# Prompt passes before the sample pass, with weight panels rounded to bf16 inside the DMA

## The edit

The sample pass moves from the first place to the last. The staging path stays in the source under `STAGED`, which is False. GpSimd begins a DMA from the f32 panel straight into the bf16 ring slot. Of each eight panels three are stored as bf16 in pass 0, three in pass 1 and two in pass 2; until then a panel is read as f32 again in every pass. `w_mod` is now 24 panels in the same ring: eight ahead of the first pass, 16 between the short-convolution steps of pass 0. The gate rows are made from one transposed copy by a selecting matmul, in pass 0 after stage D. With the sample pass last, the inputs of the next pass are prepared within each pass (`early`).

```diff
+NMOD = 24
+STAGED = False
-    passes = [Pass(0, "sample", 0, 0)]
-    for seq in range(2):
-        for st in range(4):
-            passes.append(Pass(len(passes), "prompt", seq, st))
+    passes = [Pass(seq * 4 + st, "prompt", seq, st) for seq in range(2) for st in range(4)]
+    passes.append(Pass(8, "sample", 0, 0))
...
+        def kept_in(i):
+            return 0 if STAGED else (0, 0, 1, 1, 1, 2, 2, 2)[i % 8]
+        def source(g):
+            p, key = stream[g]
+            if key[0] == "mod":
+                return wmodp[key[1]], False
+            i = pan_order.index(key)
+            return (wpan[i], p == kept_in(i)) if p <= kept_in(i) else (None, False)
+        def arrived(g):
+            if STAGED and g in f32_at:
+                return casting(g).by(g)
+            if g in f32_at:
+                return cast_l[g % NS].by(g)
+            return ring_l[g % NS].by(g)
+        def early(P):
+            return P.idx > 0 or not STAGED
...
+            def panels(P, *task):     # GpSimd's program
+                for g in range(state["load"], min(task_end[P.idx, task] + NS, len(stream))):
+                    src, keep = source(g)
+                    if not STAGED and src is not None:
+                        if g >= NS:
+                            pool.wait_ge(*mm.by(*pan_until[g - NS]))
+                            if source(g - NS)[1]:
+                                pool.wait_ge(*wbf_s[g % NS].by(g - NS))
+                        pool.dma_start(out=ring[:, g % NS, :], in_=src).then_inc(*cast_l[g % NS].done(g))
+                    state["load"] = g + 1
...
+            def panels(P, *task):     # SyncE's program
+                for g in range(state["load"], min(task_end[P.idx, task] + NS, len(stream))):
+                    state["load"] = g + 1
+                    src, keep = source(g)
...
+                    elif src is None:
+                        store_panels(0)
+                        sp.wait_ge(*mm.by(*pan_until[g - NS]))
+                        if source(g - NS)[1]:
+                            sp.wait_ge(*wbf_s[g % NS].by(g - NS))
+                        i = pan_order.index(stream[g][1])
+                        if stream[g][0] == kept_in(i) + 1:
+                            kept = stream.index((kept_in(i), stream[g][1]))
+                            sp.wait_ge(*wbf_s[kept % NS].by(kept))
+                        sp.dma_start(out=ring[:, g % NS, :], in_=wbf[i]).then_inc(*ring_l[g % NS].done(g))
+                    if keep:
+                        state["pend"].append(g)
+                        store_panels(2)
...
+            def mod_products(part, lo, hi):
+                first, last = ((0, 8), (8, NMOD))[part]
+                if lo == first:
+                    fresh(pe, ("mod", part), mod_w.by("fm", part), part == 1)
+                for i in range(lo, hi):
+                    g, wp = panel(passes[0], ("mod", i))
...
             def C(P, cp):
...
+                if P.idx == 0:
+                    mod_products(1, 8 + cp * 4, 12 + cp * 4)
```

More of the change, by code:

```diff
@@ L336, in build_program @@
         ring_l = [sig(f"panel_loaded{i}", 16) for i in range(NS)]
+        cast_l = [sig(f"panel_cast_loaded{i}", 16) for i in range(NS)]
         x_l = [[sig(f"x_loaded{q}{b}", 16) for b in range(4)] for q in range(2)]
@@ L361, in tensor_program, with panel @@
             state = {"g": 0}
-            def panel(key):
+            def panel(P, key):
                 g = state["g"]
                 state["g"] += 1
-                if g < NPAN:
-                    if len(pan_order) == g:
+                if len(stream) == g:
+                    stream.append((P.idx, key))
+                    if P.idx == 0 and key[0] != "mod":
                         pan_order.append(key)
[L369 to L374, removed]
+                    if source(g)[0] is not None:
+                        f32_at[g] = len(f32_at)
+                assert stream[g] == (P.idx, key)
+                pe.wait_ge(*arrived(g))
@@ L375, in panel, with ended @@
                 return g, ring[:, g % NS, :]
+            def ended(P, *task):
+                task_end[P.idx, task] = state["g"]
             def until(g, *key):
                 pan_until[g] = key
[L380 to L388, removed]
@@ L390, in gate_rows @@
-            def gate_rows(P, npart):
+            def mod_products(part, lo, hi):
[4 more added lines that the diff above has]
+                    g, wp = panel(passes[0], ("mod", i))
+                    for oc in (2 * i, 2 * i + 1):
+                        for kc in range(8):
+                            ins = pe.matmul(ps("mod", part)[:, oc * 4:(oc + 1) * 4], lhsT=wp[:, (oc % 2) * 1024 + kc * 128:(oc % 2) * 1024 + (kc + 1) * 128],
+                                            rhs=cTb[:, kc, :], start=kc == 0, stop=kc == 7)
+                        ins.then_inc(*mm.done("mod", oc))
+                    until(g, "mod", 2 * i + 1)
+                if hi == last and part == 1:
+                    banks.let_go(("mod", part))
+                ended(passes[0], "mod", hi)
@@ new lines, in gate_rows @@
+            def gate_rows(P):
+                npart = 128 if P.prompt else 64
+                pe.wait_ge(*mod_w.by("fm", 1))
+                for which, mi in enumerate((2, 5)):
+                    for half in range(2):
+                        p_ = fresh(pe, ("mt", P.idx, which, half), modT_w.by(P.idx, which, half))
+                        for cc in range(4):
+                            ins = pe.matmul(p_[0:4, cc * 128:(cc + 1) * 128], lhsT=modfm[:, mi * 8 + half * 4 + cc, :], rhs=idf[:], start=True, stop=True)
+                        ins.then_inc(*mm.done("mt", P.idx, which, half))
@@ L393, in gate_rows @@
                         p_ = fresh(pe, ("gtc", P.idx, which, half), gtc_w.by(P.idx, which, half))
[L394 to L397, removed]
+                        pe.wait_ge(*modT_w.by(P.idx, which, half))
+                        pe.matmul(p_[:npart, :], lhsT=selt[0:4, P.seq if P.prompt else 2, 0:npart], rhs=tmp[0:4, which * 2 + half, :], start=True, stop=True
+                                  ).then_inc(*mm.done("gtc", P.idx, which, half))
             def rows_to_hT(P, stage, bi):
@@ L416, in P1 @@
                 for which in range(2):
-                    g, wp = panel(("q" if which == 0 else "k", h))
+                    g, wp = panel(P, ("q" if which == 0 else "k", h))
                     for e in range(2):
@@ L420, in P1 @@
                     until(g, "qk", P.idx, h, which, 1)
+                    ended(P, "P1", h, which)
             def P2(P, h):
-                g0, wv0 = panel(("v", h, 0))
-                g1, wv1 = panel(("v", h, 1))
+                g0, wv0 = panel(P, ("v", h, 0))
+                g1, wv1 = panel(P, ("v", h, 1))
                 n = P.n
@@ L434, in P2 @@
                 for j2 in range(2):
-                    g, wg = panel(("g", h, j2))
+                    g, wg = panel(P, ("g", h, j2))
                     for jj in range(2):
@@ L522, in stage_D @@
                     until(gr, "yr", P.idx, m)
+                    ended(P, "D", m)
             def stage_E(P):
-                pans = [[panel(("wout", ch, half)) for half in range(2)] for ch in range(2)]
+                pans = [[panel(P, ("wout", ch, half)) for half in range(2)] for ch in range(2)]
                 pe.wait_ge(*merged_w.by(P.idx, 7))
@@ L543, in stage_E @@
                 rows_to_hT(P, "E", nblk - 1)
+                ended(P, "E")
             def G(P, ch, pi):
-                g, wp = panel(("down", ch, pi))
+                g, wp = panel(P, ("down", ch, pi))
                 if pi == 0:
@@ L602, in tensor_program @@
             pe.wait_ge(*const_l.all(NCONST))
-            mod_products()
-            rows_to_hT(passes[0], "A", 0)
+            pe.wait_ge(*mod_w.by("c"))
+            mod_products(0, 0, 8)
+            for bi in range(4):
+                rows_to_hT(passes[0], "A", bi)
             tasks = {"P1": P1, "P2": P2, "R1": R1, "R2a": R2a, "R2b": R2b, "C": C}
             for i, P in enumerate(passes):
[L607 to L610, removed]
+                if P.st == 0 and P.idx > 0:
+                    gate_rows(P)
                 pe.wait_ge(*hT_w.by(P.idx, "A", len(P.blocks) - 1))
@@ L614, in tensor_program, with casts @@
                 stage_D(P)
+                if P.idx == 0:
+                    gate_rows(P)
                 stage_E(P)
                 stage_FG(P, passes[i + 1] if i + 1 < NPASS else None)
-            assert state["g"] == NPASS * NPAN
+            assert state["g"] == NPASS * NPAN + NMOD
         def scalar_program(act):
             state = {"cast": 0}
[L623 to L628, removed]
+            def casts(P, *task):
+                for g in range(state["cast"], min(task_end[P.idx, task] + NS, len(stream))):
+                    if STAGED and f32_at.get(g, 1) % 2 == 0:
                         act.wait_ge(*wst_l[0].by(g))
                         if g >= NS:
```

(147 more changed lines are left out.)

225 lines of the change are left out of this document (109 added, 116 removed).

## What the kernel has to compute

```python
def _trunk(x, c, pos, ret_state, conv_state, ffn_state, p):
    x = _layer_norm(x, ln_in_g, ln_in_b)
    mod = (c @ w_mod[l] + b_mod[l])[:, None, :]
    sh_t, sc_t, g_t, sh_c, sc_c, g_c = jnp.split(mod, 6, axis=-1)
    h = x * (1.0 + sc_t) + sh_t
    mix, s_new, ch_new = _token_mixer(h, pos, ...)   # projections, retention, gated conv, w_out
    x = _layer_norm(ALPHA * x + g_t * mix, ln1_g[l], ln1_b[l])
    h2 = x * (1.0 + sc_c) + sh_c
    ffn, fh_new = _conv_ffn(h2, ...)                 # w_up, short conv, gelu, w_down
    x = _layer_norm(ALPHA * x + g_c * ffn, ln2_g[l], ln2_b[l])
    return x, s_new, ch_new, fh_new

def reference(...):
    y_prompt, ret_p, conv_p, ffn_p = _trunk(x_prompt, c_prompt, pos_prompt, None, None, None, p)
    y_sample, ret_s, conv_s, ffn_s = _trunk(x_sample, c_sample, pos_sample,
                                            state_retention, state_shortconv, state_ffn_conv, p)
```

## Where the time went without the edit

| | before |
|---|---|
| median of 3 runs (lowest to highest) | 4751.09 us (4527.13 to 4755.38) |
| the profiled execution | 4525.91 us |
| its span, slowest core | 4524.2 us |
| TensorE matmul busy | 3283.8 us (73%) |
| VectorE / ScalarE / GpSimd busy | 46% / 25% / 15% |
| moved by DMA | 625.59 MB, mean 138 GB/s |

### Profiler output for the unedited kernel

How to read it: one execution, slowest core, us unless ns; L and a number is a source line. 1 busy time by engine, 2 the same in 40 slices (tenths; PEclk the granted TensorE clock), 3 DMA queues, 4 the chain that set the end, 5 groups by cost and what they waited for, 6 DMA issues and landing times.

```text
span 4524.2 us, 56000 instructions; the slowest of 8 cores (4502.7 to 4524.2 us)
## 1 busy us (share of the span) xinstructions
PE 3283.8 (73%) x16351; PEld 1513.0 (33%) x16632; DVE 2084.7 (46%) x5087; ACT 1147.7 (25%) x1647; POOL 688.7 (15%) x919
## 2 busy tenths in 40 slices
PE   1222223897879788978887868977897789788977
PEld 1111111443334333433343334433443344333433
DVE  1222234535554446545553545365535554555454
ACT  2222231222222232213221412132213222232222
POOL 0000002002210221021202130123002300230022
PEclk9855555998989899989998979988998899899988
DMA  8778993333433243324333422333232333343333
GB/s 255 230 231 277 295 315 111 96 115 102 133 112 111 99 148 115 106 98 149 126 104 111 149 89 94 131 114 140 92 112 103 137 115 117 103 135 131 117 106 108
DMA packets 164374, 625.59 MB, mean 138 GB/s; under 512 B 20720, under 2 KB 20976, under 8 KB 151920
## 3 DMA queue, kind: packets, MB, share of 16 engines
q1 hardware_dynamic: 164048, 621.98, 41.8%
q0 software_dynamic: 32, 0.00, 0.0%
HBM read 547.09 MB, written 74.83 MB: 137 GB/s over the span
## 4 chain that ended last, share of the span: by engine, by line
PE 50%; DVE 23%; DMA 14%; issue 9%; ACT 2%; DVEq 1%; SPq 1%; POOL 1%; POOLq 0%; ACTq 0%
PE ps L411 34%; DMA xa<-wpan 8%; PE ps L555 7%; PE ps L429 4%; DVE st L860 3%; DVE hT L871 2%; DMA ring<-wbf 2%; DMA xa<-wmod 2%; DMA xa<-xp 2%; DVE st6h L933 1%; DVE nr L848 1%; DVE ring L828 1%; DVE nr L846 1%; PE ps L468 1%; DVE nr L850 1%
## 5 line engine op out<-in xcount | busy, mean ns | idle before, releaser
L411 PE MATMUL ps<-hT,ring 128*128 128x512 bf16 (+1 forms) x8190 | 1729.5, 369 | 432.2 <-ACT onb L685 98.5
L411 PEld LDWEIGHTS ps<-hT,ring 128*128 128x128 bf16 x8352 | 781.1, 102 | 1358.8 <-issue 535.0
L555 PE MATMUL ps<-ring,gbuf 128*128 128x512 bf16 (+1 forms) x1413 | 354.1, 401 | 140.6 <-DVE gbuf L1049 108.7
L411 PE MATMUL ps<-gbuf,ring 128*128 128x512 bf16 (+1 forms) x1696 | 352.0, 363 | 5.4 <-DVE gbuf L986 3.8
L997 DVE TENSOR_TENSOR tmp<-tmp,ps 128x512 f32<-128x512 f32 (+1 forms) x144 | 91.1, 636 | 495.8 <-PE ps L411 472.8
L429 PE MATMUL ps<-ring,hT 128*128 128x512 bf16 (+1 forms) x1056 | 265.3, 413 | 14.2 <-DVE smT L920 8.2
L1170 POOL COPY uh<-ut 128x2 f32<-128x2 f32 x80 | 14.7, 186 | 1689.3 <-DVE ut L981 1688.9
L933 DVE BATCH_NORM_STATS2 st6h<-ps 128x6 f32<-128x512 f32 (+1 forms) x136 | 94.9, 698 | 352.5 <-PE ps L473 350.5
L555 PEld LDWEIGHTS ps<-ring,gbuf 128*128 128x128 bf16 (+1 forms) x1452 | 141.6, 102 | 323.0 <-issue 188.0
L405 PE MATMUL ps<-idb,xnb 128*128 128x128 bf16 (+1 forms) x528 | 50.8, 254 | 272.8 <-ACT xnb L643 272.8
L966 DVE SCALAR_TENSOR_TENSOR yc<-ut,fwt,yc 128x512 f32<-128x512 f32 (+1 forms) x220 | 143.2, 651 | 204.9 <-ACT yc L749 150.3
(11 more groups left out here) (105 smaller groups left out, 3723.0 us busy)
## 6 DMA issues: line engine op xcount, KB each, us to landing
ring<-wbf SPq DMA_DIRECT2D x752, 512.0 KB, 3.8
xa<-wpan SPq DMA_DIRECT2D x94, 1024.0 KB, 8.4
wbf<-ring SPq DMA_DIRECT2D x94, 512.0 KB, 9.2
xa<-wmod SPq DMA_DIRECT2D x48, 512.0 KB, 6.2
xa<-xp SPq DMA_DIRECT2D x32, 512.0 KB, 9.3
yp<-xa SPq DMA_DIRECT2D x32, 512.0 KB, 2.7
rs_o<-S_p SPq DMA_DIRECT2D x16, 512.0 KB, 3.1
S_p<-sret SPq DMA_DIRECT2D x8, 512.0 KB, 12.8
```

The lines of the kernel that those rows point to most:

```text
L411: ins = pe.matmul(p_[:, 0:P.T], lhsT=weights[:, kc * ncols + col:kc * ncols + col + 128], rhs=rows[:, kc, 0:P.T], start=kc == 0, stop=kc = ...
L555: ins = pe.matmul(p_[:nb, :], lhsT=actT[:, kc, tok0:tok0 + nb], rhs=wp[:, kl * 512:(kl + 1) * 512], start=kc == 0, stop=False)
```

## Measured

New time over old: 0.9367, so faster.

The changed kernel took 4249.76 us as the median of 4 runs (4235.78 to 4621.79), beside 4644.11 for the kernel before in the same comparison (4527.13 to 4755.38); the ratio is 0.9367, 95% interval 0.9294 to 0.9439, so it is about 6.3% faster. The profiled execution spans 4237.8 us, where the one before spanned 4524.2: 286 us less.

The account below looks back on a forecast made before the run. It took staged f32 and modulation loads to bound the first 712 us. Start 60, eight prompt passes 3808, sample pass 235 and overload 120 gave 4223 us; the forecast was 4220, range 4080 to 4400.

Parts of the forecast that it names:

- The sum: Whole kernel: 60 for the start, 3808 for prompt passes, 235 for the sample pass and 120 for overload make 4223 us.
- The start, put at 60 us: Before the first projection: 8 MB of modulation weights land in 26 us; with constants, statistics and transposes about 60 us.
- Eight passes at 476 us: Prompt passes: each keeps the earlier kernel's mean after its first 712 us, (4524 - 712) / 8 = 476 us; together 3808.
- The sample pass, estimated at 235 us: Last pass: 49 MB at about 300 GB/s is 165 us; with state loads, short instructions and little prefetch, 235 us.
- The overload of the first three passes, put at 120 us: Passes 0 to 2: pass 0 loses about 60 us to excess transfer demand, later ones little; 120 us allowed for all three.
- The mechanism: Whole kernel: the staged loading of 94 panels goes, f32 loads lie under prompt passes, the sample pass reads half-size bf16 panels.
- The step that failed: Dense stages of pass 0: a panel every 3.4 us, 1 MB f32 read and 0.2 MB stored, needs 350 GB/s.
- the 317 seen: Kernel before, after 500 us: the core moved about 317 GB/s with its DMA engines 97% busy.
- The feared way to a slower kernel: Rounding transfers or GpSimd's issue reach only about 100 GB/s of f32, giving about 4650 us; slower had chance 0.07.

## Looking back

### Why the prediction was right, and which of its terms were not

**The main cause.** The kernel before spent 692 us on its start and a pass over 64 tokens, whose time was the loading of f32 weights, 94 panels and ahead of them the modulation: from 390 us on its DMA engines were 94% busy. Two things took most of that away, and with all bf16 copies stored in the first pass they add to within 13 us. Putting the prompt passes first, so that the loads lie under matmuls, gave 166 us with the old rounding path (4526 to 4360) and 179 with the new one (4394 to 4215). The rounding path by GpSimd's DMAs, with what came along with it, gave 132 us in the old order (4526 to 4394) and 145 in the new (4360 to 4215). Both together give 311, one execution each; the change as it was made got 286; it also spread the stores over three passes, which may be the difference.

**Of the 132 us of the rounding path,** read pass by pass with the sample pass still first: 54 come from the first stage itself (692.4 to 638.8 us), with the modulation's new place among them; 63 from the second pass (536.8 to 473.4), where TensorE had waited 59 us for prepared tokens and 27 for gate columns, and whose tokens can be prepared early once no staging buffer occupies their place; and 19 from the pass that begins the second sequence (500.4 to 481.7). The tail after the last matmul grew by 6.

**The spread of the stores** was no gain in the order chosen. With the sample pass first it saved 73 us (4394 to 4321), because that stage is bound by transfers throughout, 93% busy, and 70 of its 94 stores left it. With prompt passes first the stores had room under matmuls: all of them in pass 0 cost 46 us there, while spreading them, with f32 read again, cost passes 1 and 2 63 us.

**The sum came out at 4223 us for a measured 4238 because its errors cancelled.** The start, put at 60 us, took 63.5. Eight passes at 476 us took the mean over all after the sample pass, with the unprepared second pass and the tail in it; the passes without f32 average 467, so with the tail of 21.9 the term is 3759 us and not 3808. The sample pass, estimated at 235 us, took 260: with its DMA engines 64% busy, its bytes at 300 GB/s were a lower bound only, and the clock granted there was 0.61. The overload of the first three passes, put at 120 us, measured 155: 91 in pass 0, 34 in pass 1 and 29 in pass 2 above 467. So the terms were off by +3, -49, +25 and +35 us: that the total came within 15 us is luck. The mechanism, f32 loads moved under prompt matmuls and a small pass at the end that reads bf16, was right; what it left out is the second pass, which the rounding path made 63 us shorter in the old order.

**The step that failed is the reason given for that overload:** that pass 0, the first prompt pass, would ask for about 350 GB/s in its dense stages, more than the 317 seen. That demand takes a panel every 3.4 us. The feed-forward stage, up and down projection, needs 138 us for 34 panels once all are bf16, 4.1 us each; with f32 it took 143 us in pass 0, its DMA engines 78% busy:

```profile
core 3: us, PE busy (x) PEld busy (x) DVE busy (x) ACT busy (x) POOL busy (x), PEclk, DMA share, GB/s
...
479.00:622.00 143.00, 124.63 (x569) 54.53 (x568) 68.62 (x132) 50.40 (x75) 52.56 (x88) 0.93 0.78 152
```

Only stage D, the output projections with their gates, runs at that pace: 20 panels in 67 us. It took 76, 83 and 85 us in passes 0 to 2. But there the time rose while the f32 panels begun in it fell, 18, 14 and 6, and with them the DMA share:

```profile
core 3: us, PE busy (x) PEld busy (x) DVE busy (x) ACT busy (x) POOL busy (x), PEclk, DMA share, GB/s
334.00:410.00 76.00, 67.42 (x308) 29.89 (x306) 10.62 (x16) 8.66 (x15) 18.26 (x25) 0.98 0.75 147
831.00:914.00 83.00, 72.09 (x305) 30.73 (x303) 10.72 (x16) 9.16 (x16) 16.19 (x21) 0.92 0.67 148
1331.00:1416.00 85.00, 70.17 (x307) 30.40 (x305) 10.31 (x15) 9.66 (x17) 11.98 (x13) 0.94 0.63 167
1822.00:1889.00 67.00, 66.34 (x306) 29.62 (x305) 10.30 (x15) 9.71 (x17) 8.84 (x7) 1.00 0.40 136
```

What made the passes longer was not the average demand but places where panels came late. About half of pass 0's excess were the 16 modulation panels between the short convolutions: without their loads pass 0 ended at 578.8 us and not 622.0. In stage D TensorE waited 8.6, 10.4 and 14.9 us for panels in passes 0 to 2 and 0.3 in pass 3, and the granted clock, 1.00 in pass 3, was lower with the pauses. In pass 1 these were mostly f32 panels, begun when their ring slot came free; the DMA engines were busy throughout the pause from 845 to 849 us, so in such bursts the transfers did reach their limit. In pass 2 they were mostly bf16 panels, 11.0 us, which SyncE began late: its program stores a panel before it loads the next, and it waited 48.9 of the 85 us for f32 panels to land that it had to store. That GpSimd began the loads late, behind an addition, isn't the reason: with the loads moved ahead of it the kernel took 4240 us, beside 4239. How much each cause is worth is open: neither another order of SyncE's stores nor a seventh slot was tried. With all copies stored in pass 0, which takes both the f32 panels and SyncE's waits for them out of passes 1 and 2, these fell by 63 us to 472 and 462.

The 317 GB/s were also read from 60 us of one core. Over those 60 us the eight cores of the kernel before moved 300 to 324 GB/s each, and 300 to 305 over the last 200 us of the stage, their DMA engines 90 to 94% busy. The Trainium skill, page "HBM Reference", section "Specifications (TRN2)", gives about 358 GB/s to each core when both cores of a pair stream. With all eight cores loading and storing no core was seen to hold that for 60 us; for the sum the measured figure decides.

**The feared way to a slower kernel,** rounding at 100 GB/s of f32, did not occur: pass 0 alone took in 110 such panels in 558 us, about 207 GB/s of f32. A rounding transfer cost the DMA engines twice a plain one of the same landed size, 0.141% of the span per MB against 0.069%, in line with its f32 bytes, and GpSimd's part was 540 ns each. The Trainium skill, page "DMA: Bandwidth & Descriptors", section "SWDGE vs HWDGE vs iDMA", says that only transfers begun by GpSimd can change the type; the trace has all 222 of them in the software queue, and no run tried one from another engine.

### What to carry to other kernels

When a stage is bound by loads that happen once, put the pass with the most arithmetic there, and the small pass where the data has its smallest form. Price each part of such a change alone: spreading the stores saved 73 us where transfers bound the stage and nothing where matmuls covered them. Where one engine both stores and loads, look at what its stores wait for, because the loads behind them wait too. A sum that meets the measurement can still have wrong terms, so compare it term by term, and judge a demand above the transfer rate by the DMA share of that very stage.

### What the runs showed of the hardware that was not expected

The GB/s column counts a rounding transfer by what lands. The first 64 us of the changed kernel show 194 GB/s at a DMA share of 0.96, where plain f32 loads showed 317 at 0.97; with such transfers the share is the column to read. Rounding itself showed no cost beyond the f32 bytes read.

A wait of TensorE for a panel can cost more than itself. After a pause of 4.2 us in stage D of pass 1 the granted clock was 0.50 for the first 3 us, and the next 16 matmuls took 6.2 us, where 16 without a pause took 3.6. After a pause of 3.9 us in pass 2 they took 3.6 as well, so not every pause costs this.
